# Per-layer embedding stage of a two-layer trunk: weight loads issued slot by slot, `w_proj` split in halves, two transposes moved, last tile handled in two halves

## What was changed

The raw slots change places: `w_proj` goes to slot 5, the pieces of `w_gate` to slots 6, 0, 1, 3. Each load waits only until its own slot is free, where before all five waited for the last split of the expert weights. `w_proj` is split in two column halves. `turn(0)` follows `project(4)` and not `project(5)`; `keep_h(0)` and `keep_h(1)` stand ahead of most squares on ACT, and `split_h(0)`, `split_h(1)` stand ahead of the last gate split and of `combine(4)` on DVE. The final square and norm of a tile are issued in the same turn of the loop. Sigmoid, product, sum and final square of the last tile are done in halves of 512 columns. The diff leaves out the lines that only make semaphores and the wider `f_*` tiles.

```diff
--- before.py
+++ after.py
@@ -970,24 +970,25 @@
-        self.y = (xg[:], yo[:], raw[:, 1].rearrange("p (c d) -> p c d", c=2))
+        self.y = (xg[:], yo[:], raw[:, 4].rearrange("p (c d) -> p c d", c=2))
         pairs = [small[:].rearrange("p (a b) n -> p a (b n)", a=2)[:, i] for i in range(2)], [x[:].rearrange("p k n -> p (k n)") for x in xT]
-        self.RAW_P, self.RAW_G, self.SLOT_P = 0, (3, 4, 5, 6), 4
-        self.projected = [raw[:, (2, 0, 3, 4)[t // 2], t % 2 * D:(t % 2 + 1) * D] for t in range(NT)]
-        self.gate = [raw[:, 5, i * D:(i + 1) * D] for i in range(2)]
-        self.xn = [raw[:, 6, i * D:(i + 1) * D] for i in range(2)]
-        self.gain_b = raw[:, 1, 0:D]
+        self.RAW_P, self.RAW_G, self.SLOT_P = 5, (6, 0, 1, 3), 4
+        self.projected = [raw[:, (2, 5, 6, 0)[t // 2], t % 2 * D:(t % 2 + 1) * D] for t in range(NT)]
+        self.gate = [raw[:, 1, i * D:(i + 1) * D] for i in range(2)]
+        self.xn = [raw[:, 3, i * D:(i + 1) * D] for i in range(2)]
+        self.gain_b = raw[:, 4, 0:D]
@@ -997,16 +998,31 @@
 
 
+    def parts(self, t):
+
+        return [slice(0, D)] if t < NT - 1 else [slice(0, BANK), slice(BANK, D)]
+
+    def by_half(self, x, half):
+
+        return x.rearrange("p (k n) -> p k n", k=KP)[:, :, half * BANK:(half + 1) * BANK]
+
     def load_ahead(self, sp):
         sp.dma_start(self.gcol[:], self.gain.rearrange("o (p k) -> p (o k)", p=P)).then_inc(self.gcol_in, 16)
         sp.wait_ge(self.exp_w_lo_set, N_USES)
         sp.dma_start(self.pn, self.p_l.rearrange("(t p) d -> p t d", p=P)).then_inc(self.p_in, 16)
 
     def sync(self, sp, count):
-        sp.wait_ge(self.exp_w_lo_set, count * PIECES + (N_USES + AHEAD))
+        def freed(slot):
+            splits_left = {RAW_OF[q]: (q - PIECES if q >= AHEAD else q) for q in range(PIECES)}[slot]
+            sp.wait_ge(self.exp_w_lo_set, count * PIECES + (N_USES + 1 + splits_left))
+
+        freed(self.RAW_P)
         sp.dma_start(self.raw[:, self.RAW_P], self.w_proj.rearrange("(p k) n -> p (k n)", p=P)).then_inc(self.wp_in, 16)
         for i, done in enumerate(self.wg_in):
+            freed(self.RAW_G[i])
             sp.dma_start(self.raw[:, self.RAW_G[i]], self.w_gate.rearrange("(p k) n -> p (k n)", p=P)[:, i * PIECE:(i + 1) * PIECE]).then_inc(done, 16)
+        freed(4)
+        sp.sem_inc(self.passed, 1)
         sp.wait_ge(self.exp_x_turned, count + (NE + 1))
         sp.wait_ge(self.exp_y_out[0], count * 16 + 16 * NE // 2)
         sp.wait_ge(self.exp_y_out[1], 16 * NE // 2)
@@ -1038,13 +1054,14 @@
         def project(t):
             pe.wait_ge(self.pT_lo_set, t // 4 + 1)
             if t == 0:
-                pe.wait_ge(self.wp_lo_set, 1)
                 pe.wait_ge(self.exp_y_ready, count + NE)
             if t == 1:
                 pe.wait_ge(self.pT_lo_set, 2)
             if t >= 2:
                 pe.wait_ge(self.kept, t - 1)
             for half in range(2):
+                if t == 0:
+                    pe.wait_ge(self.wp_lo_set, half + 1)
                 for k in range(KP):
                     cols = slice(k * D + half * BANK, k * D + (half + 1) * BANK)
                     last = three_passes(nc, self.out[t % 2][:, half * BANK:(half + 1) * BANK], [x[t // 4][:, (KP * (t % 4) + k) * P:(KP * (t % 4) + k + 1) * P] for x in (self.hT_hi, self.hT_lo)],
@@ -1069,11 +1086,13 @@
                     cols = slice(k % 2 * D + half * BANK, k % 2 * D + (half + 1) * BANK)
                     last = three_passes(nc, self.out[t % 2][:, half * BANK:(half + 1) * BANK], [x[t % 2][:, k * P:(k + 1) * P] for x in (self.hT_hi, self.hT_lo)],
                                         (self.w_hi[:, k // 2, cols], self.w_lo[:, k // 2, cols]), k == 0, k == KD - 1)
+                if t == NT - 1 and half == 0:
+                    last.then_inc(self.summed, 1)
             last.then_inc(self.summed, 1)
 
         for t in range(NT):
             project(t)
-            if t == 5:
+            if t == 4:
                 turn(0)
         turn(1)
         for t in range(NT):
@@ -1097,7 +1116,7 @@
         def keep_projected(t):
             act.wait_ge(self.summed, t + 1)
             if t == 2:
-                act.wait_ge(self.wp_lo_set, 1)
+                act.wait_ge(self.wp_lo_set, 2)
             if t in (4, 6):
                 act.wait_ge(self.wg_lo_set, t - 2)
             nc.scalar.copy(self.projected[t], self.out[t % 2]).then_inc(self.kept, 1)
@@ -1113,19 +1132,21 @@
             nc.scalar.copy(self.hT_hi[t % 2], self.px[:]).then_inc(self.hT_hi_set, 1)
 
         def gate(t):
-            act.wait_ge(self.summed, NT + t + 1)
             if t == 0:
                 act.wait_ge(self.wg_lo_set, 6)
             if t >= 2:
                 act.wait_ge(self.added, t - 1)
-            nc.scalar.activation(self.gate[t % 2], self.out[t % 2], ACT.Sigmoid, scale=self.rstd[:, t:t + 1]).then_inc(self.kept, 1)
+            for i, cols in enumerate(self.parts(t)):
+                act.wait_ge(self.summed, NT + t + 1 + i)
+                nc.scalar.activation(self.gate[t % 2][:, cols], self.out[t % 2][:, cols], ACT.Sigmoid, scale=self.rstd[:, t:t + 1]).then_inc(self.kept, 1)
 
         def final_square(t):
-            act.wait_ge(self.added, t + 1)
             act.wait_ge(self.squares, NT)
-            if t:
-                act.wait_ge(self.f_squares, t)
-            nc.scalar.activation(self.junk, h[:, t], ACT.Square, accum_out=self.f_ss[:, t:t + 1]).then_inc(self.f_squares, 1)
+            for i, cols in enumerate(self.parts(t)):
+                act.wait_ge(self.added, t + 1 + i)
+                if t:
+                    act.wait_ge(self.f_squares, t + i)
+                nc.scalar.activation(self.junk[:, cols], h[:, t, cols], ACT.Square, accum_out=self.f_ss[:, t + i:t + i + 1]).then_inc(self.f_squares, 1)
 
         def final_root(t):
             act.wait_ge(self.f_inv_ready, t + 1)
@@ -1133,33 +1154,31 @@
 
         keep_p(0)
         act.wait_ge(self.wp_in, 16)
-        nc.scalar.copy(self.w_hi[:, self.SLOT_P], self.raw[:, self.RAW_P]).then_inc(self.wp_hi_set, 1)
+        for half in range(2):
+            nc.scalar.copy(self.by_half(self.w_hi[:, self.SLOT_P], half), self.by_half(self.raw[:, self.RAW_P], half)).then_inc(self.wp_hi_set, 1)
         keep_p(1)
         act.wait_ge(self.gcol_in, 16)
         for t in range(NT):
             if t < 4:
                 split_gate(t)
             keep_projected(t)
-            if t >= 2:
-                square(t - 2)
-            if t == 5:
+            if t == 4:
                 keep_h(0)
-        square(NT - 2)
-        square(NT - 1)
+            if t >= 5:
+                square(t - 5)
+        keep_h(1)
+        for t in range(3, NT):
+            square(t)
         act.wait_ge(self.inv_ready, 1)
         nc.scalar.activation(self.rstd[:], self.inv[:], ACT.Sqrt).then_inc(self.rstd_ready, 1)
         act.wait_ge(self.rstd_ready, 1)
-        keep_h(1)
         for t in range(NT):
             gate(t)
             if t + 2 < NT:
                 keep_h(t + 2)
-            if self.final is not None and t:
-                final_square(t - 1)
-                final_root(t - 1)
-        if self.final is not None:
-            final_square(NT - 1)
-            final_root(NT - 1)
+            if self.final is not None:
+                final_square(t)
+                final_root(t)
 
     def vector(self, dve):
         nc, h = self.core.nc, self.core.h
@@ -1186,13 +1205,18 @@
             nc.vector.tensor_tensor(self.hT_lo[t % 2], self.px[:], self.hT_hi[t % 2].bitcast(F32), ALU.subtract).then_inc(self.hT_lo_set, 1)
 
         def add(t):
-            dve.wait_ge(self.kept, NT + t + 1)
-            nc.vector.tensor_tensor(self.gate[t % 2], self.gate[t % 2], self.projected[t], ALU.mult).then_inc(self.multiplied, 1)
-            dve.wait_ge(self.multiplied, t + 1)
-            nc.vector.tensor_tensor(h[:, t], h[:, t], self.gate[t % 2], ALU.add).then_inc(self.added, 1)
+            for i, cols in enumerate(self.parts(t)):
+                gate = self.gate[t % 2][:, cols]
+                dve.wait_ge(self.kept, NT + t + 1 + i)
+                nc.vector.tensor_tensor(gate, gate, self.projected[t][:, cols], ALU.mult).then_inc(self.multiplied, 1)
+                dve.wait_ge(self.multiplied, t + 1 + i)
+                nc.vector.tensor_tensor(h[:, t, cols], h[:, t, cols], gate, ALU.add).then_inc(self.added, 1)
 
         def final_mean(t):
-            dve.wait_ge(self.f_squares, t + 1)
+            dve.wait_ge(self.f_squares, t + len(self.parts(t)))
+            if t == NT - 1:
+                nc.vector.tensor_tensor(self.f_ss[:, t:t + 1], self.f_ss[:, t:t + 1], self.f_ss[:, t + 1:t + 2], ALU.add).then_inc(self.f_both, 1)
+                dve.wait_ge(self.f_both, 1)
             nc.vector.tensor_scalar(self.f_ss[:, t:t + 1], self.f_ss[:, t:t + 1], 1.0 / D, EPS, ALU.mult, ALU.add).then_inc(self.f_meant, 1)
             dve.wait_ge(self.f_meant, t + 1)
```

(21 more changed lines are left out.)

## The computation

```python
h = x                                             # 1024 tokens x 1024, f32
for i in range(2):
    hn = rmsnorm(h, mix_norm[i])
    h = h + (chunk_gmlp if i == 0 else dsa_attention)(hn, ...)
    h = h + hier_moe(rmsnorm(h, ffn_norm[i]), ...)            # 32 experts, two per token
    gate = jax.nn.sigmoid(rmsnorm(h, ple_norm[i]) @ ple_w_gate[i])   # 1024 x 1024
    h = h + gate * (p[i] @ ple_w_proj[i])                            # 256 x 1024
return rmsnorm(h, final_norm)
```

## Baseline

| | layer 1's embedding (us of the span) |
|---|---|
| profiled execution | 2952.76 us, span 2950.9 us |
| PE / DVE / ACT busy, whole span | 91% / 64% / 52% |
| first projection matmul | 2810.01 |
| transposes of tile 1; first gate matmul of tile 0 | 2837.47; 2838.36 |
| transposes of tile 2 | 2854.93 |
| gate matmuls of tile 1 end | 2869.6 |
| eight transposes of each later tile | 0.89 us |
| sigmoids of tiles 2 to 6 start | 2881.45, 2893.23, 2905.02, 2916.81, 2928.59 |
| granted PE clock 2855 to 2861; 2861 to 2939.5 | 0.53; 1.00 |
| PE busy 2861 to 2939.5 | 78.43 of 78.50 us |
| PE busy 2939.5 to the end | 0 of 11.4 us |

### One profiled run, no edit

The page is one execution under the profiler, slowest core; times in us unless marked ns, Lnnn a source line. Parts: engine busy times, 40 slices in busy tenths (PEclk is TensorE's granted clock), DMA queues, the critical chain, the costliest instruction groups (busy, mean ns, idle before and its releaser), DMA issues. The chain is left out here.

```text
span 2950.9 us, 31434 instructions
## 1 busy us (share of the span) xinstructions
PE 2676.7 (91%) x11904; PEld 2075.4 (70%) x11906; DVE 1887.1 (64%) x2543; ACT 1526.6 (52%) x1699; POOL 180.6 (6%) x158
## 2 busy tenths in 40 slices
PE   6999989983999999988979997698948999999988
PEld 5888868773888888876745443454837888888867
DVE  4112134436889899866343888765267998888864
ACT  4212120123787878755233555455026777888754
POOL 0000000001111111100000000100001111111000
PEclk8999989996999999988999999799978999999999
DMA  3222253215999999975011000001048999999841
GB/s 144 104 87 99 76 190 113 73 65 216 372 383 385 383 383 381 376 274 219 1 41 58 1 29 1 9 1 57 1 167 322 384 381 381 385 385 390 316 156 57
DMA packets 129541, 578.62 MB, mean 196 GB/s; under 512 B 28912, under 2 KB 32880, under 8 KB 74736
## 3 DMA queue, kind: packets, MB, share of 16 engines
q1 hardware_dynamic: 110096, 543.02, 48.0%
q0 software_dynamic: 19296, 33.60, 3.0%
HBM read 549.28 MB, written 63.96 MB: 208 GB/s over the span
## 5 line engine op out<-in xcount | busy, mean ns | idle before, releaser
L1318 DVE TENSOR_TENSOR exp_w_lo<-experts_raw,exp_w_hi 128x2048 fp32r<-128x2048 f32 x400 | 909.4, 2289 | 147.0 <-ACT exp_w_hi L1315 144.6
L1315 ACT CAST exp_w_hi<-experts_raw 128x2048 fp32r<-128x2048 f32 x400 | 762.4, 1913 | 183.5 <-PE exp_ph L355 87.0
L353 PE MATMUL exp_ph<-exp_w_hi,exp_xT_hi 128*128 128x512 f32 x1200 | 477.8, 398 | 6.1 <-DVE exp_xT_lo L1306 5.5
L355 PE MATMUL exp_ph<-exp_w_hi,exp_xT_lo 128*128 128x512 f32 x1200 | 470.6, 392 | 0.0
L354 PE MATMUL exp_ph<-exp_w_lo,exp_xT_hi 128*128 128x512 f32 x1200 | 470.0, 392 | 0.0
L353 PE MATMUL exp_py<-exp_w_hi,exp_small 128*128 128x512 f32 x672 | 273.0, 406 | 21.0 <-DVE exp_w_lo L1210 12.4
L355 PE MATMUL exp_py<-exp_w_hi,exp_small 128*128 128x512 f32 x672 | 268.0, 399 | 0.0
L354 PE MATMUL exp_py<-exp_w_lo,exp_small 128*128 128x512 f32 x672 | 267.4, 398 | 0.0
L353 PEld LDWEIGHTS exp_ph<-exp_w_hi,exp_xT_hi 128*128 128x128 f32 x1200 | 228.2, 190 | 54.1 <-DVE exp_xT_lo L1306 6.7
L355 PEld LDWEIGHTS exp_ph<-exp_w_hi,exp_xT_lo 128*128 128x128 f32 x1200 | 227.0, 189 | 48.7
L354 PEld LDWEIGHTS exp_ph<-exp_w_lo,exp_xT_hi 128*128 128x128 f32 x1200 | 227.5, 190 | 45.1
(11 more groups left out here) (333 smaller groups left out, 3908.9 us busy)
## 6 DMA issues: line engine op xcount, KB each, us to landing
experts_raw<-in_moe_w SPq DMA_DIRECT2D x400, 1024.0 KB, 7.8
gm_in_chunks<-in_a_w_in SPq DMA_DIRECT2D x8, 2048.0 KB, 8.3
gmlp_rows<-gin_act_out SPq DMA_DIRECT2D x64, 256.0 KB, 2.0
gout_v<-gmlp_rows SPq DMA_DIRECT2D x16, 512.0 KB, 5.0
gout_u<-gmlp_rows SPq DMA_DIRECT2D x16, 512.0 KB, 4.0
gout_raw<-in_a_w_out SPq DMA_DIRECT2D x16, 512.0 KB, 9.0
xn_rows<-ffn_xn SPq DMA_DIRECT2D x16, 512.0 KB, 2.6
experts_raw<-in_ple_w_gate SPq DMA_DIRECT2D x8, 1024.0 KB, 10.9
```

The lines of the kernel that those rows point to most:

```text
L353: nc.tensor.matmul(out, x[0], w[0], start=first, stop=False)
L355: return nc.tensor.matmul(out, x[1], w[0], start=False, stop=last)
L1315: return nc.scalar.copy(w_hi[:, slot], raw[:, source])
L1318: return nc.vector.tensor_tensor(w_lo[:, slot], raw[:, source], w_hi[:, slot].bitcast(F32), ALU.subtract)
```

## Expected

TensorE was taken as the bound of both embedding stages. Terms of 14.5 + 14.5 + 1.7 + 1.1 = 31.8 us, less 2.5 us for unseen waits, gave 2923 us, range 2915 to 2932.

## Measured

New time over old: 0.9909, so faster.

The changed kernel takes 2925.89 us (median of four runs, 2923.46 to 2929.52) against 2952.65 us in four runs of the kernel before: 26.8 us less, a ratio of 0.9909 with a 95% interval of 0.9897 to 0.992. Its profiled execution took 2925.29 us, with a span of 2923.5 us. The forecast was 2923 us, range 2915 to 2932.

A forecast was written before the change was run, and what follows sets the result against it.

The forecast's parts named there:

- 12 us per layer: Both embedding stages, tiles 0 and 1 copied out of PSUM early: 4.8 + 5.4 + 1 + 2 - 1 us.
- The first gate matmul: Embedding, tile 0 taken ahead of the fourth combine and last gate split: first gate matmul about 4.8 us earlier.
- The other part of the 12 us: Around tile 1: 5.4 us wait, 1 us transposes, 2 us clock, less 1 us for the first sigmoid.
- The clock term: Behind tile 2's wait: transposes took 1.94 instead of 0.9 us, then 4 us at half clock, worth about 2 us.
- The halves of `w_proj`: Start of the projections: split halves start them about 1.7 us earlier, of a 6.0 us wait.
- A quiet scatter: Last scatter before the embedding: loads already through, so first combines come up to 4 us earlier.
- The order of the copies: Both embedding stages: tiles 0 and 1 copied out of PSUM early, 12 us per layer.
- The early loads and the halves of `w_proj` together: Start of the embedding: earlier combines and projections, with projections then limiting, counted as 2.5 us more per layer.
- unseen waits: Whole sum: 2.5 us taken off for waits not seen, mainly copies on ScalarE.
- The last tile's halves: Last tile of each layer: shorter sigmoid, product and sum, 1.7 us in layer 0 and 1.1 in layer 1.
- table load in the open: End of layer 1: a table load for the root becomes exposed, leaving 1.1 us of saving.
- The rival: Gate matmuls: PE at half clock for two gate tiles per layer, 11 us each, near 2965 us; slower given 0.01.

## Looking back

### Why the prediction was right, and where its steps missed

**The main cause: tiles 0 and 1 of `h` are taken out of PSUM early.** The forecast gave 12 us per layer to copying these two tiles out ahead of most squares and combines. With these instructions moved in the kernel before and nothing else changed, the time fell from 2951.42 to 2928.56 us, 22.9 us of the 26.8 that the whole change brought. In the traces it was 10.4 us in layer 0 and 10.5 in layer 1. PE was the bound on both sides of the place, so each of its waits there was end-to-end time: 5.4 and 2.6 us in layer 1, 3.8 and 3.2 us in layer 0, all gone. Tile 1 is the larger part: with its copy and low part alone put back behind the root, the two stages grew by 14.7 us. The step held, with about 1.5 us per layer too much.

**The first gate matmul was forecast too early.** The forecast had it come 4.8 us earlier, 2.6 us for PE's wait ahead of the transposes of tile 1 and the rest for a combine taken out from in front of it on DVE. From the first projection to those transposes PE took 27.5 us before and 25.3 us with the instructions moved in layer 1, and 29.4 and 25.2 us in layer 0: 2.2 and 4.2 us. PE's own waits there, 2.6 and 3.2 us, were most of what could be won; the combine on DVE was not a second saving. In layer 1 the granted clock took some back: in the 6 us behind the wait for `w_proj` it was 0.76 before and 0.55 with the instructions moved, 1.3 us by these figures. The other part of the 12 us, forecast at 7.4 us for tile 1, was 8.4 us in layer 1 (32.2 to 23.8 us from those transposes to the sigmoid of tile 1) and 7.3 us in layer 0.

**The clock term was right in layer 1.** The forecast added 3 us for slow transposes and matmuls behind the long wait. Before, the clock of the 6 us behind that wait was 0.53, a loss of 2.8 us; in layer 0 it was 0.72 behind each of the two waits, 1.7 us each. With tile 1 put back behind the root in the changed kernel, PE waited 6.9 us in layer 1, the clock of the next 6 us was 0.53, and the layer grew by 9.2 us: more than the wait alone.

**The halves of `w_proj` were right in layer 1.** The first projection was forecast 1.7 us earlier. In layer 1 it came 6.04 us after ACT's copy of the last block's output instead of 7.86 us, and also 6.04 us in the changed kernel with all loads held back as before, so the halves did it. In layer 0 it came after 6.10 instead of 8.19 us, but after 7.97 us with the loads held back: there it was mostly the earlier load.

**A quiet scatter in layer 1 was wrong.** The forecast had the loads start about 6 us earlier, be through when the last scatter starts, and up to 4 us less for it. They started 3.7 us earlier: `w_proj` was issued 2.1 us ahead of ACT's copy of the last but one block's output, where before it was issued 1.6 us behind it. In layer 1 the scatter was issued at 2790.25 us, and in 2789 to 2795 us the DMA still moved 346 GB/s; the reads behind it could start at 2796.97 us, 6.7 us after the scatter's issue against 8.4 us before. In layer 0, where the loads had started some 20 us earlier (1333.12 against 1353.86 us), the same step held: 2.6 us instead of 7.7. The miss in layer 1 had no price that shows, since PE was busy with projections until 2820 us anyway.

**What the early loads cost was not in the sum.** The forecast looked at what they would collide with in the embedding, and not at the gather of the experts' last extra block, which they overlap in layer 0. It landed after 8.1 instead of 3.9 us, PE waited 5.4 instead of 1.2 us, and the stretch between the outputs of the two extra blocks took 28.67 instead of 23.95 us. With one more wait that holds the loads until the rows have been turned it took 23.90 us. What the loads won is more: with all of them held back as before, the two embeddings grew by 6.9 us (5.7 and 1.2) while this stretch shrank by 5.4 us, and the kernel took 2927.97 us against 2925.89. The trace of the kernel before had a sign of it: the gather of the extra block before, with loads of expert weights in flight, took 6.3 us.

**The sum, term by term.** The forecast's terms added up to 31.8 us; the three stretches cut out of the traces give 25.4 us. The order of the copies brought 20.9 us where 24 were forecast. The early loads and the halves of `w_proj` together brought 6.3 us in the two embeddings, the difference of the changed kernel to the one with the order alone less the last tile, where 5 were forecast. The last tile brought 2.9 us where 2.8 were forecast. The gather cost 4.7 us where nothing was forecast. That the total came out within 3 us of the forecast is partly luck: the forecast took 2.5 us off for unseen waits and named ScalarE's copies for them, while the largest unseen wait was for a DMA; and 1.4 us of the 26.8 measured lie outside the stretches that the change touches.

**The last tile's halves were right.** The forecast split the sigmoid, product and sum of the last tile in two. From the last sigmoid to the next norm's first square in layer 0: 5.03 us before, 3.56 us after, 1.5 us saved of the 1.7 forecast. From the last sigmoid to the end in layer 1: 11.4 and 10.0 us, 1.5 us saved where 1.1 was forecast. The forecast's table load in the open is there, in the chain of the changed kernel that ended last:

```profile
2913.54 0.70 ACT experts_raw L1141
2914.26 0.70 DVE experts_raw L1211
2914.99 0.70 DVE h L1213
2915.72 0.72 ACT exp_silu_out L1149 x2
2916.45 1.28 ACT L1153
2917.99 1.28 DVE experts_raw L1230
```

The 1.28 us of L1153 is that load; before, it was done while the last tile's sum ran on DVE. The Trainium skill, page "ScalarE: Activation LUTs", section "What ACT_TABLE_LOAD costs", gives about 1283 ns for the load, which agrees with the 1.28 us here, and adds about 1380 ns of drain for every switch to a different set. The drain is not seen here: the load starts at the end of the square, and the chain's next piece, the scale on DVE, starts 0.26 us after the load's end, with the root in between. With that drain in the chain the saving in layer 1 would be near zero, an estimate from the page's figure; the measured 1.5 us decides.

**The rival fell.** PE at half clock for two gate tiles per layer, near 2965 us, did not come: the granted clock was 1.00 in all of 2801 to 2913.5 us in layer 1, and in layer 0 in the stretches from 1389 to 1482 us, where the gate matmuls run.

Open: whether holding the loads until the last gather's rows have been turned makes the whole kernel faster than the changed one. It took 2922.87 us. The traces have 4.8 us less in the stretch of the gather, but of the 3.0 us between the medians 1.2 us are the difference between the two medians of the kernel before (2952.65 and 2951.42 us), and runs of one kernel differ by more. Also open is why the stretches outside those compared here gave the other 1.4 us.

### What to carry to other kernels

Where one PSUM tile passes from tile to tile through a copy on another engine, put that copy as early in the engine's order as its data allow, ahead of work that only the end of the stage needs; here this was worth about 10.5 us a layer for instructions that cost the same. A load that may start earlier is not free: list every small transfer of the stage before that it will now overlap, as the 1 MB loads here gave back in one gather (4.7 us) most of what they won (6.9 us, against the same kernel with its loads late). Where an engine is the bound, what can be won is its own idle time and the low clock behind it; work removed on another engine is not added on top. And when a sum has no line for what earlier traffic delays, give it one instead of a round allowance.

### What was not expected of the hardware

The gather of the last extra block, of at most 128 rows of 4 KB, took 8.1 and 8.5 us to land beside 1 MB loads, and 2.2 to 3.9 us in the four traces where none was issued beside it. The same gather one block earlier, beside loads of expert weights, took 5.6 to 6.3 us in all six.

PE's clock fell behind every wait of 3.2 us or more that was looked at, yet not by the same amount. Over the 6 us that began with layer 1's first projection, after a wait of 4.2 us in each of four kernels, it was 0.62 in the changed kernel, 0.60 with its loads late, and 0.72 with the loads held or with tile 1 late: 0.6 to 0.7 us of difference in the same code. After a wait of 6.0 us at the same place it was 0.76 in the kernel before and 0.55 with the moved instructions alone, 1.3 us of difference. After the 3.16 and 3.78 us waits of the kernel before in layer 0 it was 0.72, and 0.53 behind the 5.4 us wait of its layer 1 (2855 to 2861 us). A single trace of each kernel therefore leaves differences of about 1 us between stretches open.
